# Recurrent branch: key scores and transposes of later steps placed elsewhere, and two kinds of accumulator opened apart

### Which function is being tuned?

```python
def rwkv7_scan(r, decay, k, v, kk, a, s0):
    ...
    def step(s, inp):
        r_t, w_t, k_t, v_t, kk_t, a_t = inp
        sa = jnp.einsum('bhij,bhj->bhi', s, -kk_t)
        s = (s * w_t[:, :, None, :] + sa[..., None] * (kk_t * a_t)[:, :, None, :]
             + v_t[..., None] * k_t[:, :, None, :])
        return s, jnp.einsum('bhij,bhj->bhi', s, r_t)
    s_fin, out = lax.scan(step, s0.astype(F32), xs)
...
for d in range(2):
    ...
    if d == 1:
        seqs = tuple(jnp.flip(t, 1) for t in seqs)
    o, s = rwkv7_scan(*seqs, s0[:, d])
```

### What does the change do?

Only TensorE's program is touched.

- `open_outputs` is parted into `open_state` and `open_output`. The state sum of a group's first step is opened after V3 as before, its output sum after the Ye products. The state sum of the second step is opened ahead of the TaT transposes, its output sum inside the state stage as before.
- At the end of the state stage of steps 0 and 2, the "Ab" scores of step s + 2 follow the transposes (`turns`) of that step, ahead of the next step's state stage.
- A group then opens with the "Ab" scores and `turns` of its second step alone (the first group of a pair of heads also with those of step 0); the X transposes of the first step come ahead of its "Ak" scores, those of the second behind them.

```diff
--- before.py
+++ after.py
@@ -710,22 +710,26 @@
 
                         opened = {}
 
-                        def open_outputs(s):
-
+                        def open_state(s):
+
+                            if s == 3:
+                                return
                             TA, TB = B(s, "TA", 2), B(s, "TB")
                             got(s, ("TB", "act"))
-                            opened["S", s] = ticket(pe, ("S", l, p, s), 1, "dve") if s != 3 else None
-                            for d in range(2) if s != 3 else ():
-                                mm(psum[:, opened["S", s] + P * d:opened["S", s] + P * d + P], TB[:, 2 * d + 1, :],
-                                   TA[:, d, :], d == 0, False)
+                            opened["S", s] = at = ticket(pe, ("S", l, p, s), 1, "dve")
+                            for d in range(2):
+                                mm(psum[:, at + P * d:at + P * d + P], TB[:, 2 * d + 1, :], TA[:, d, :], d == 0, False)
+                            hold(at)
+
+                        def open_output(s):
+
+                            TA = B(s, "TA", 2)
                             opened["O", s] = at = ticket(pe, ("O", l, p, s), 1, "dve")
                             for u in range(4):
                                 d, hs = u // 2, slice(64 * (u % 2), 64 * (u % 2) + 64)
                                 mm(psum[hs, at + P * d:at + P * d + P], TA[:, d, hs], B(s, "ArkT")[:, u, :],
                                    d == 0, False)
                             hold(at)
-                            if s != 3:
-                                hold(opened["S", s])
 
                         def halves64(s, key, by, second, lhsT_at):
 
@@ -749,14 +753,8 @@
                             return (B(s, "OffX")[64 * c:64 * c + 64, u, 64 - 64 * c:128 - 64 * c],
                                     slice(64 - 64 * c, 128 - 64 * c))
 
-                        for s in steps:
-                            if s in (0, 1, 3):
-                                turns(s)
-                        for s in steps:
-                            scores(s, "Ab", B_)
-                        scores(steps[0], "Ak", K_)
-                        beat(0)
-                        for s in steps:
+                        def untransposed(s):
+
                             pe.wait_ge(dve_XT.sem, dve_XT[l, p, s])
                             at = ticket(pe, ("X", l, p, s), 1, "act")
                             for u in range(4):
@@ -765,6 +763,18 @@
                                     last = mm(psum[cs, at + 64 * u:at + 64 * u + 64], B(s, "XX", 8)[cs, u, :], ident2[cs, :],
                                               True, True)
                             last.then_inc(filled.sem, filled.mark(("X", l, p, s)))
+
+                        if steps[0] == 0:
+                            turns(0)
+                            scores(0, "Ab", B_)
+                        for s in steps[1:]:
+                            scores(s, "Ab", B_)
+                            turns(s)
+                        beat(0)
+                        untransposed(steps[0])
+                        scores(steps[0], "Ak", K_)
+                        for s in steps[1:]:
+                            untransposed(s)
                         for s in steps:
                             got(s, ("X", "act"))
                             XT, X = B(s, "XX", 8)[:, 0:4, :], B(s, "XX", 8)[:, 4:8, :]
@@ -821,7 +831,7 @@
                         for s in steps:
                             got(s, ("V2", "dve"))
                             block(s, "V3", "dve", B(s, "E"), B(s, "G"))
-                        open_outputs(steps[0])
+                        open_state(steps[0])
                         beat(8)
                         for s in steps:
                             got(s, ("V3", "dve"), ("AV", "act"))
@@ -830,10 +840,13 @@
                         for s in steps:
                             got(s, ("Ya", "act"), ("Ya", "dve"))
                             halves64(s, "Ye", "dve", 0, carried)
+                        open_output(steps[0])
                         beat(10)
                         for s in steps:
                             got(s, ("Ye", "dve"))
                             halves64(s, "Yb", "act dve", 1, solved)
+                        for s in steps[1:]:
+                            open_state(s)
                         for s in steps:
                             got(s, ("Yb", "act"), ("Yb", "dve"))
                             if s != 4:
@@ -857,9 +870,9 @@
                                 for d in range(2):
                                     mm(psum[:, at + P * d:at + P * d + P], st[:, d, :], F(d, R_, s), False, False)
                                 if s + 1 in steps:
-                                    open_outputs(s + 1)
+                                    open_output(s + 1)
                                 got(s, ("U", "dve"))
-                            at, s_at = opened["O", s], opened["S", s]
+                            at, s_at = opened["O", s], opened.get(("S", s))
                             for d in range(2) if s != 3 else ():
                                 last = mm(psum[:, s_at + P * d:s_at + P * d + P], TB[:, 2 * d, :], U[:, d, :],
                                           False, True)
@@ -876,6 +889,7 @@
                                 release(s_at)
                             if s in (0, 2):
                                 turns(s + 2)
+                                scores(s + 2, "Ab", B_)
 
                     pe.wait_ge(dve_rkr.sem, dve_rkr[l, p])
                     sums(("bonus", l, p), bd, [item("r", p)], by="dve")
```

### What does the profiler show before the change?

The page is one execution under the profiler, slowest core; times in us unless marked ns, Lnnn a source line. Parts: engine busy times, 40 slices in busy tenths (PEclk is TensorE's granted clock), DMA queues, the critical chain, the costliest instruction groups (busy, mean ns, idle before and its releaser), DMA issues.

```text
span 2795.2 us, 49465 instructions
## 1 busy us (share of the span) xinstructions
PE 2675.4 (96%) x21716; PEld 1717.3 (61%) x21716; DVE 1179.6 (42%) x2329; ACT 853.1 (31%) x1366; POOL 33.8 (1%) x62
## 2 busy tenths in 40 slices
PE   8999999999998999999999999999999899999997
PEld 2585766757566566555555858586866656655554
DVE  1452626455387344111134545454638734411112
ACT  1332314242245454100013243433325545410000
POOL 0000000000000000000000000000000000000000
PEclk9999999999999999999999999999999999999998
DMA  8101011020201000222231010100000100012221
GB/s 333 53 10 70 24 41 54 9 85 2 78 24 35 32 9 23 106 68 68 87 98 55 2 41 9 40 10 33 17 26 31 35 32 8 24 57 73 68 77 64
DMA packets 35844, 140.79 MB, mean 50 GB/s; under 512 B 4592, under 2 KB 4624, under 8 KB 35120
## 3 DMA queue, kind: packets, MB, share of 16 engines
q1 hardware_dynamic: 31968, 116.74, 12.8%
q0 software_dynamic: 3664, 20.88, 2.1%
HBM read 130.62 MB, written 6.98 MB: 49 GB/s over the span
## 4 chain that ended last, share of the span: by engine, by line
PE 84%; DVE 8%; ACT 6%; issue 2%; DMA 1%; POOL 0%; ACTq 0%; DVEq 0%; SPq 0%; POOLq 0%
PE psum L508 82%; PE psum L511 2%; DVE tmp L1413 1%; DVE tmp L1416 1%; DVE m_nm L1888 1%; ACT tmp L1138 1%; DVE tmp L1424 1%; ACT tmp L1385 1%; DVE acts L1413 1%; DMA ring<-units 1%; ACT L1133 0%; DVE tmp L1420 0%; DVE tmp L1785 0%; ACT L1129 0%; ACT L1288 0%
## 5 line engine op out<-in xcount | busy, mean ns | idle before, releaser
L508 PE MATMUL psum<-hT,ring 128*128 128x128 f32 (+1 forms) x3904 | 1119.9, 441 | 9.6 <-DVE hT L1421 7.6
L508 PEld LDWEIGHTS psum<-hT,ring 128*128 128x128 f32 x3904 | 610.3, 192 | 531.2 <-issue 518.6
L508 PE MATMUL psum<-tmp 64*64 64x64 f32 (+9 forms) x10624 | 702.0, 258 | 49.0 <-DVE tmp L1416 17.4
L508 PEld LDWEIGHTS psum<-tmp 64*64 64x64 f32 (+3 forms) x10624 | 551.6, 149 | 165.8 <-issue 55.3
L1138 ACT ACTIVATE tmp<-psum 128x512 f32<-128x512 f32 (+6 forms) x406 | 213.8, 530 | 549.6 <-PE psum L508 478.5
L508 PE MATMUL psum<-acts,ring 128*128 128x512 f32 (+1 forms) x768 | 210.8, 434 | 0.0
L1138 ACT ACTIVATE acts<-psum 128x640 f32<-128x640 f32 (+4 forms) x206 | 109.5, 531 | 324.8 <-PE psum L508 302.3
L1416 DVE TENSOR_TENSOR tmp<-tmp,psum 128x640 f32<-128x640 f32 x32 | 26.3, 821 | 375.4 <-ACT tmp L1403 205.6
L1413 DVE TENSOR_TENSOR tmp<-psum,tmp 128x256 f32<-128x256 f32 (+2 forms) x184 | 75.7, 411 | 250.6 <-PE psum L508 188.6
L508 PEld LDWEIGHTS psum<-acts,ring 128*128 128x128 f32 x768 | 117.3, 191 | 92.1 <-issue 92.1
L1403 ACT ACTIVATE tmp<-psum 128x640 f32<-128x640 f32 x32 | 22.5, 703 | 443.6 <-PE psum L508 443.6
(11 more groups left out here) (152 smaller groups left out, 1851.4 us busy)
## 6 DMA issues: line engine op xcount, KB each, us to landing
ring<-units SPq DMA_DIRECT2D x218, 512.0 KB, 3.5
small_sb<-small POOLq DMA_DIRECT2D x2, 2944.0 KB, 11.5
hT<-xT POOLq DMA_DIRECT2D x1, 2560.0 KB, 10.9
tmp<-xT POOLq DMA_DIRECT2D x8, 320.0 KB, 4.4
x_keep<-hT POOLq DMA_DIRECT2D x8, 320.0 KB, 4.6
tmp<-x_keep POOLq DMA_DIRECT2D x8, 320.0 KB, 3.5
yT<-acts POOLq DMA_DIRECT2D x8, 320.0 KB, 3.5
tmp<-masks SPq DMA_DIRECT2D x1, 1536.0 KB, 9.2
```

The lines of the kernel that those rows point to most:

```text
L508: return nc.tensor.matmul(out, lhsT, rhs, start=start, stop=stop, skip_group_check=True)
```

### How long did it take before?

| | before |
|---|---|
| time, median of 3 (lowest to highest) | 2799.92 us (2799.54 to 2800.91) |
| the profiled execution: its time, its span | 2796.96 us, 2795.2 us |
| TensorE (PE) busy | 2675.4 us, 96% |
| TensorE's weight loads (PEld) busy | 1717.3 us, 61% |
| VectorE (DVE) busy | 1179.6 us, 42% |
| ScalarE (ACT) busy | 853.1 us, 31% |
| chain that ended last | PE 84%, DVE 8%, ACT 6%, issue 2% |
| granted TensorE clock | 0.99 |

### What happened to the run time?

Change in run time: +0.22%.

The changed kernel takes 2806.18 us (median of 17 executions, 2799.52 to 2809.22) against 2799.80 us (2796.58 to 2802.62) of the kernel before: a ratio of 1.0022, with a 95% interval of 1.0014 to 1.0029. It is slower by about 6.4 us, which is small (0.2%) but clear of the noise.

A forecast was written before the change was run, and what follows sets the result against it. The prediction took TensorE to bound the kernel where the change acts. It summed 16 x 0.7 + 8 x 0.5 = 15 us won, took off 5 us in all, and forecast 2790 us, range 2780 to 2800.

The forecast's parts named there:

- TensorE bounds the recurrent branch, and only its idle time can be won back: In a two-step group of the recurrent branch TensorE is busy 33.44 of 34.78 us; only the idle 1.3 us can be won.
- Output opening between Ye and Yb, state opening ahead of TaT, Ak scores behind the first X transposes: 15 us: Moved work fills TensorE's idle time: 0.7 us in each of 16 two-step groups, 0.5 in each of 8 prompt groups.
- The 0.5 us of each group between Ye and Yb: Output opening moved behind Ye fills TensorE's idle 0.51 us there; the first Ya starts earlier, about 0.5 us won.
- The 0.2 us ahead of TaT: The second step's state opening, put ahead of the transposes TaT, fills TensorE's idle 0.20 us there.
- Against it 5 us: the pushed-back state step, the X transposes of steps 2 and 3 that wait for the masks, and some tenths for PSUM banks: Losses from early scores: second state step up to 0.95 us later, X transposes 0.3 us in 8 groups, PSUM some tenths.
- its part for PSUM banks: Early scores need a pair of PSUM banks while two sums are held, which may cost some tenths.
- The X transposes of steps 2 and 3, for which 2.4 us were taken off: X follows one score product and the transposes, while VectorE masks after its last output sum: 0.3 us in 8 groups.
- The strongest way to be slower: the scores' banks wait for an output sum's eviction, 1.2 us in each of 16 groups, 2804 us: Scores' PSUM banks wait for eviction, about 1.2 us in 16 groups, against 15 us won: 2804 us; slower overall 0.10.

### Why was the prediction wrong?

The main cause: the "Ab" scores of steps 2 and 4, put ahead of the next step's state stage, cost 18.7 us, and the rest of the change won 12.1. With these early scores alone taken back the kernel took 2787.44 us, against 2806.18 with them and 2799.55 before the change. Between the profiled executions the early scores cost 17.4 us, and 14.4 of these lie where the scores of step 2 went. The prediction was 2790 us, 2780 to 2800.

- *TensorE bounds the recurrent branch, and only its idle time can be won back.* Right as to what can be won: one group of two steps had 1.34 us of idle in 34.73 us, and without the early scores 0.77 in 34.15, at the same busy time. But the busy time did not stay as it was when products were issued in another order. With the early scores in place, that group's TensorE was busy 0.45 us longer for the same matmuls.
- *Output opening between Ye and Yb, state opening ahead of TaT, Ak scores behind the first X transposes: 15 us.* Right in kind, a little high: 12.1 us. The 0.5 us of each group between Ye and Yb went. The 0.2 us ahead of TaT did not: in steps 0 and 1 it came back as 0.26 us behind them, and in steps 2 and 3 it stayed, since step 3 opens only an output sum. From Ya copy to Ya copy, the stretches into steps 2 and 3, summed over the 8 pairs of heads, shrank by 6.4 us and those into the prompt step (step 4) by 6.8. The six stretches into the next pair of a layer grew by 1.6. In the first group of each pair of heads the Ak scores, now right behind the first X transposes, wait for ScalarE: 0.28 us in six of the eight pairs, 0.48 to 0.49 in the other two.
- *Against it 5 us: the pushed-back state step, the X transposes of steps 2 and 3 that wait for the masks, and some tenths for PSUM banks.* This is the step that failed. The term is 18.7 us, and its part for PSUM banks rested on no row. It splits by three runs: with PSUM banks picked for the first pair of heads alone, 7.1 us went; with banks picked everywhere, 2.0 us more; and 9.6 us stayed that went only with the early scores themselves. The X transposes of steps 2 and 3, for which 2.4 us were taken off, did not wait at all in the changed kernel.
- *The strongest way to be slower: the scores' banks wait for an output sum's eviction, 1.2 us in each of 16 groups, 2804 us.* The mechanism was real, but the forecast's sum held only some tenths for it. It struck in eight groups and not in 16, since the least recently used pair of banks is another one in each group: 1.38 us in three, 0.57 in two, 0.36 in three. In two groups the Ak scores waited 1.62 us for banks of the early scores besides. That is 6.4 us of waits for an output sum, 9.6 with the masks, in place of the 19 that this price gives. The measured 2806.18 us lies near 2804 by luck: the rest came from the clock and from the price of the place, which this rival did not hold.
- *Not foreseen: the clock.* Right behind two of the waits of 1.38 us TensorE ran at its lower level for a while, which cost 1.6 us each time. With banks picked in that pair of heads alone the kernel took 2799.12 us, 7.1 us less. Of these, 2 x 1.38 are the waits and 2 x 1.6 the falls that the profiled execution shows; the other 1.1 us are not placed. That execution was one of the quicker ones, at a mean clock of 0.988, and nine of the 17 ran at 0.987, so the typical one may have lost more to the clock. An idle time of 1.3 us put near the same place in the kernel before did not bring the clock down, so the wait alone is not the whole cause of a fall. The Trainium skill, "TensorE: Matmul & The Clock Gate", section "A second HAM failure mode: psum-queue depth-cycling", says of another kernel that cycling through PSUM banks left TensorE idle between groups of matmuls often enough that its clock swung between the two levels. This trace agrees as to the two levels, 1.00 before and during the wait and a mean of 0.57 in the 3.77 us after it; but here the clock fell behind two single waits among sixteen groups, and did not swing.
- *Not foreseen: the price of the place.* With banks picked everywhere, one group still took 0.67 us more than without the early scores. Two score products issued apart take 2.14 us, in one run 1.93. The scores that follow the closing sums at once were given the bank of the state sum just closed, which VectorE still read: 0.25 us. Joins took the other 0.2. Between the profiled executions, the early scores of step 2 cost 5.3 us in that kernel, 0.4 to 1.2 in each of 8 places, and those of step 4 cost 2.7, of which 2.2 lie in the two places where they waited 0.74 us for a bank. TensorE was busy 5.1 us longer and idle 4.3 us longer. How the idle part divides between the place and left-over bank waits was not parted group by group.

The early scores did what they were for: in the group that was read, VectorE started masking step 2 with no pause, where it had waited 0.90 us. That was idle time of an engine that did not set the end.

### What carries over to other kernels?

An independent product moved ahead of a dependent one wins only if it fills idle time of the engine that bounds the stretch. Here TensorE was busy in the place where the early scores went, so they only pushed the state step back. Where the move also broke a run of like products in two, it cost 0.2 us more in the place that was read. Where PSUM banks are handed out by least recent use, moving one allocation forward changes every later choice: follow the choice through the program and see what lies in the bank and when it is evicted, before pricing the move. A change made of several parts is to be priced part by part: this one holds a gain of 12.1 us (2787.44 us) under a loss of 18.7.

### What did the runs show of the hardware?

- The clock can fall behind a wait of 1.4 us. In the profiled execution of the changed kernel the granted clock was 1.00 up to the end of such a wait and 0.57 in the 3.77 us that followed, in the first pair of heads of the first layer, and 0.56 in 3.80 us in that of the second; with the banks picked in that pair alone it fell behind a wait of 1.61 us elsewhere, to 0.62 on the mean over 4.30 us. One such fall cost 1.5 to 1.6 us beyond the wait.
- It does not fall behind every such wait. Behind the third wait of 1.38 us it stayed up at 1.00 in the same execution, and the kernel before with three idle times of 1.3 us put into the same groups lost 3.1 us and kept a clock of 0.990 to 0.991 in 11 executions. What else must come together was not found.
- A score product (8 instructions, 64 x 256) takes 1.07 us by itself, 1.93 us for two in a run and 2.79 for three (in the kernel before, from 465.55 to the start of the next run at 468.34), so each time such a run is broken up costs about 0.2 us.
